# Work reordered around the first scores of a two-layer decoder, weight pieces fetched further ahead, and the first projection begun by passes

## The chip, the cores and the metric

The kernel runs on one core of one Trainium2 chip. The metric is the device time of one execution in microseconds (us). A core has five engines with instruction streams of their own: TensorE (PE, matrix products), VectorE (DVE), ScalarE (ACT), GpSimd (POOL) and SyncE (SP, which here only issues DMA transfers). They meet through semaphores: an instruction waits until a counter has reached a number, and raises another when it is done.

## The reference

Two layers over 1024 tokens of width 1024, all in float32. Layer 0 is latent attention (MLA) with 8 heads. Layer 1 is sparse attention (DSA): a small indexer scores all keys of a query, the 256 best are kept, and 8 heads in two groups of shared keys and values attend to these. Both have a gate z and add a per-layer embedding.

```python
q, k, v, q_idx, k_idx, w_idx, z = jnp.split(h @ w_in, DSA_SPLITS, axis=-1)
logits = jnp.einsum('bqhd,bkd->bqhk', qi, k_idx) * (IDX_DIM ** -0.5)
score = jnp.einsum('bqhk,bqh->bqk', jax.nn.relu(logits), wi * (IDX_HEADS ** -0.5))
score = jnp.where(causal[None], score, -jnp.inf)
_, idx = lax.top_k(score, top_k)             # 256 keys of each query
s = jnp.einsum('bqgrd,bqkgd->bqgrk', qb, k_sel) * scale
pr = jax.nn.softmax(s, axis=-1)
o = jnp.einsum('bqgrk,bqkgd->bqgrd', pr, v_sel)
out = (o * jax.nn.silu(z)) @ w_out
```

## The kernel before

Each float32 product is made as three products of a faster type (fp32r): every operand is split into a high and a low half, and PE adds the two mixed products (low of the one by high of the other) and high x high (lines L2090, L2091 and L2092 in one helper). ACT mostly makes high halves, DVE and POOL low ones. Weights come in pieces of 128 x 512: SP loads a piece into `raw`, POOL makes its high half `ring_hi` (L1411) and its low half `ring_lo` (L1414); the first few are split by ACT (L1552) and DVE (L1784). Semaphore `w_hi` counts high halves of those first pieces and `w0` low ones; `hi` and `lo` do so for the activations.

`plan()` writes one list of steps by hand; each engine then walks the whole list in that order and carries out its share of every step, so the list alone sets the order on every engine, SP's DMA issues included. A step knows the counts it must wait for. `ahead(chunk, job)` puts the weight piece of a coming projection among the jobs of the one before it: with job 0 two pieces, then one each.

The first projection of layer 0 works on four tiles of 128 tokens together. While its inputs arrive, PE runs WARM products on a tile of ones.

In layer 1 a chunk is a projection to 512 columns in eight jobs, one for each token tile. Chunks 3 and 4 make q (each job's result is rotated on DVE and stored to DRAM by SP), chunks 5 and 6 make z (16 jobs, z job 0 to 15; DVE multiplies by the row scale in L1853, ACT applies silu in L1610). During these jobs DVE and ACT also run the search that finds, for each query of the tiles 2 to 7, the value of the 256th best score: 32 rounds of one bit (`search`), ACT tallying some tiles (L1592) and DVE the others (L1993, L2001). Behind it come `last_step` and, in the order of the list SELECT = [6, 4, 7, 3, 5, 2], a `sel` for each of these tiles (L2039 to L2044 on DVE, L1602 on ACT), which settles ties among equal scores by a running count. POOL turns a selection into a mask (`mask_first`, `mask`).

`z_extra(k)` adds other work behind z job k: rounds of the search, one `sel` per job, the split of the first head's q and of the keys, the split of v (`v_split`: ACT copies 128 x 1024 in L1689, DVE makes the low half in L2082), and, behind job 14, the first two score blocks.

A score step S(qb) takes one query block of 128 of one head against its keys up to the diagonal: PE makes the scores, DVE adds the mask and takes the maximum (L2062), ACT the exponential (L1674), POOL the normalised weights (L1447), PE the transposes (L2329), ACT and DVE their halves (L1485, L1705), PE the products with v. Each head goes through its eight blocks in turn; the next head's q is transposed (L2155) at its fourth.

## Time and profile before

| | before |
|---|---|
| median of three runs | 1289.53 us (1289.3 to 1290.39) |
| profiled execution | 1288.91 us |
| its span, first to last instruction | 1287.0 us |
| PE busy | 1267.0 us (98%) |
| DVE, ACT, POOL busy | 813.2, 595.0, 510.1 us (63%, 46%, 40%) |
| mean granted TensorE clock | 0.999 of full |

The profiled execution is a run of its own, 1.91 us longer than its span, and views of the trace count time from the start of the span. PE's share is near the whole, so the time can fall only by little without taking products away. In a timeline a row is start, duration, engine, line, operation, output<-input, and in brackets how long the engine was idle just before and who released it.

### The profile page before, as it was taken

What the parts mean: (1) busy time and instruction counts of PE and PEld (TensorE: products, weight loads), DVE (VectorE), ACT (ScalarE), POOL (GpSimd) and SP (SyncE); (2) the same over time, 40 slices, a digit from 0 to 9 for tenths busy, and PEclk for the clock granted to TensorE, in tenths of its full rate; (3) what the DMA queues carried; (4) which work ended last, traced back from release to release, by engine and by line L of the source; (5) the groups of instructions that cost most, each with busy time, mean ns of one, the idle gap of its engine ahead of it and who ended that gap; (6) DMA issues with size and microseconds to landing.
All of it is one profiled execution on the core that took longest, in us unless ns stands there. A gap on an engine that the chain in (4) does not pass through costs nothing.

```text
span 1287.0 us, 19413 instructions
## 1 busy us (share of the span) xinstructions
PE 1267.0 (98%) x6735; PEld 1086.3 (84%) x6735; DVE 813.2 (63%) x1588; ACT 595.0 (46%) x1175; POOL 510.1 (40%) x691
## 2 busy tenths in 40 slices
PE   9999999999999999999999999999899999999997
PEld 7888889999998888888888887888789998888885
DVE  7444546555656636546888789989878776344234
ACT  8422145454444214213345566684666664124222
POOL 2541044554546632333410423232566657432201
PEclk9999999999999999999999999999999999999999
DMA  6232432121112432322321323243222212431123
GB/s 212 76 116 81 132 107 78 40 72 50 58 34 67 131 99 83 98 72 83 114 61 42 99 82 107 90 131 99 91 83 83 74 46 70 138 108 38 53 66 90
DMA packets 94655, 111.16 MB, mean 86 GB/s; under 512 B 10208, under 2 KB 56544, under 8 KB 94560
## 3 DMA queue, kind: packets, MB, share of 16 engines
q1 hardware_dynamic: 94560, 109.92, 27.8%
q8 instruction: 57, 0.93, 0.3%
q14 instruction: 38, 0.31, 0.1%
HBM read 78.96 MB, written 27.79 MB: 83 GB/s over the span
## 4 chain that ended last, share of the span: by engine, by line
PE 79%; DVE 13%; ACT 5%; issue 2%; DMA 0%; POOL 0%; DVEq 0%; POOLq 0%; SPq 0%; ACTq 0%
PE psum L2090 22%; PE psum L2092 22%; PE psum L2091 22%; PE psum L2329 5%; ACT psum L1592 4%; DVE gz L1985 3%; PE psum L2313 3%; DVE act_lo L1705 2%; PE psum L2297 2%; DVE p L1713 1%; DVE psum L1714 1%; PE psum L2155 1%; DVE cs L2040 1%; DVE bits_u L1993 1%; DVE bits_u L2001 1%
## 5 line engine op out<-in xcount | busy, mean ns | idle before, releaser
L2090 PE MATMUL psum<-act_hi,ring_lo 128*128 128x512 f32 x640 | 251.5, 393 | 1.7 <-POOL ring_lo L1414 0.7
L2092 PE MATMUL psum<-act_hi,ring_hi 128*128 128x512 f32 x640 | 249.3, 390 | 0.0
L2091 PE MATMUL psum<-act_lo,ring_hi 128*128 128x512 f32 x640 | 249.2, 389 | 0.0
L1411 POOL CAST ring_hi<-raw 128x512 fp32r<-128x512 f32 x120 | 80.2, 668 | 347.4 <-DMA raw<-in_dsa_w_in 175.7
L2090 PE MATMUL psum<-ring_hi,act_lo 128*128 128x512 f32 x432 | 169.0, 391 | 2.6 <-POOL ring_lo L1414 2.0
L2091 PE MATMUL psum<-ring_lo,act_hi 128*128 128x512 f32 x432 | 168.2, 389 | 0.0
L2092 PE MATMUL psum<-ring_hi,act_hi 128*128 128x512 f32 x432 | 168.2, 389 | 0.0
L1414 POOL TENSOR_TENSOR ring_lo<-raw,ring_hi 128x512 fp32r<-128x512 f32 x120 | 161.7, 1347 | 9.7
L1705 DVE TENSOR_TENSOR act_lo<-psum,act_hi 128x512 fp32r<-128x512 f32 (+2 forms) x228 | 125.0, 575 | 57.6 <-ACT act_hi L1485 31.2
L2090 PEld LDWEIGHTS psum<-act_hi,ring_lo 128*128 128x128 f32 x640 | 120.2, 188 | 27.6 <-DVE act_lo L1705 1.6
L2092 PEld LDWEIGHTS psum<-act_hi,ring_hi 128*128 128x128 f32 x640 | 120.1, 188 | 25.2
L2091 PEld LDWEIGHTS psum<-act_lo,ring_hi 128*128 128x128 f32 x640 | 120.3, 188 | 24.1
L1446 POOL TENSOR_TENSOR small<-small 128x1 f32<-128x1 f32 x128 | 70.2, 548 | 158.4 <-ACT p L1674 106.1
L2090 PE MATMUL psum<-act_hi,act_lo 128*128 128x256 f32 (+3 forms) x416 | 126.1, 303 | 0.6 <-DVE act_lo L1705 0.4
L1485 ACT ACTIVATE act_hi<-psum 128x512 fp32r<-128x512 f32 (+1 forms) x196 | 88.7, 491 | 79.1 <-PE psum L2329 78.4
L2091 PE MATMUL psum<-act_lo,act_hi 128*128 128x256 f32 (+3 forms) x416 | 122.9, 295 | 0.0
L2092 PE MATMUL psum<-act_hi 128*128 128x256 f32 (+3 forms) x416 | 122.6, 295 | 0.0
L1592 ACT ACTIVATE psum<-xr,bits_u 128x768 f32<-128x768 f32 (+2 forms) x96 | 97.2, 1013 | 51.2 <-DVE bits_u L2001 40.2
L2090 PEld LDWEIGHTS psum<-ring_hi,act_lo 128*128 128x128 f32 x432 | 81.1, 188 | 20.0 <-POOL ring_lo L1414 2.5
L2092 PEld LDWEIGHTS psum<-ring_hi,act_hi 128*128 128x128 f32 x432 | 81.1, 188 | 17.0
L2091 PEld LDWEIGHTS psum<-ring_lo,act_hi 128*128 128x128 f32 x432 | 81.1, 188 | 16.4
L1674 ACT ACTIVATE p<-p,small 128x896 f32<-128x896 f32 (+7 forms) x86 | 67.0, 780 | 42.3 <-DVE small L2054 31.7
(321 smaller groups left out, 2553.4 us busy)
## 6 DMA issues: line engine op xcount, KB each, us to landing
raw<-in_dsa_w_in SPq DMA_DIRECT2D x48, 256.0 KB, 3.1
gz<-z_scratch SPq DMA_DIRECT2D x16, 512.0 KB, 3.4
raw<-in_ple_w_gate SPq DMA_DIRECT2D x32, 256.0 KB, 3.2
raw<-in_mla_w_in SPq DMA_DIRECT2D x19, 256.0 KB, 3.1
xr<-in_x_t SPq DMA_DIRECT2D x16, 256.0 KB, 6.1
z_scratch<-gz SPq DMA_DIRECT2D x16, 256.0 KB, 2.0
raw<-in_mla_w_out SPq DMA_DIRECT2D x16, 256.0 KB, 3.4
p<-in_x_t SPq DMA_DIRECT2D x16, 256.0 KB, 3.0
```

The costliest lines, as they stand in the source:

```text
L1411: last = nc.gpsimd.tensor_copy(dst, src[:, c0:c0 + cols])
L1414: last = nc.gpsimd.tensor_tensor(dst, src[:, c0:c0 + cols], hi.bitcast(F32), ALU.subtract)
L1446: linked(nc.gpsimd.tensor_tensor(one_over, sm[:, n["ps"]:n["ps"] + 1], minus_one, ALU.pow))
L1485: nc.scalar.activation(dst, src, ACT.Copy).then_inc(sem["hi"], 1)
L1592: nc.scalar.activation(bank(6, (t + 1) * P), score_at(t), ACT.Sign, bias=u_cand.bitcast(F32)[:, i:i + 1], scale=-1.0, accum_out=cnt[:, i:i ...
L1674: nc.scalar.activation(rows[ps][:, 0:keys], rows[ps][:, 0:keys], ACT.Exp, bias=nb[:, ps:ps + 1], scale=-1.0, accum_out=sm[:, ps:ps + 1]).t ...
L1705: nc.vector.tensor_tensor(dst, src, hi.bitcast(F32), ALU.subtract).then_inc(sem["lo"], 1)
L1985: linked(nc.vector.tensor_scalar(gz[:, 0:(t + 1) * P], score_at(t), cand[:, i:i + 1], 0.0, ALU.is_lt, ALU.add, accum_out=cnt[:, i:i + 1]))
L2090: nc.tensor.matmul(dst, lhs(1), rhs(0), start=start, stop=False)
L2091: nc.tensor.matmul(dst, lhs(0), rhs(1), start=False, stop=False)
L2092: return nc.tensor.matmul(dst, lhs(0), rhs(0), start=False, stop=stop)
L2329: last = nc.tensor.transpose(bank(b)[:, i * P:(i + 1) * P], rows[n["ps"]][:, c:c + P], ident[:])
```

## The change

Five parts.

At the start, the load of the gain columns `gcol` goes from SP's queue to ACT's, nine warm-up products stand in place of eleven, and the first two of the eight reduction steps of the first projection go by passes: for the four token tiles first high x high, which needs no low half, then low activations x high weights, then high activations x low weights (`a` and `b` below are 1 where the low half of activation or weight is taken). Steps 2 to 7 are as before.

`ahead` gets a lead: in layer 1's q chunks and in the first z chunk, job 0 issues three pieces and the jobs behind it one each, two jobs ahead of use.

Of the work that `z_extra` adds, `sel` for tile 5 and the split of v move from ahead of z job 14's rest to behind the two first scores, joined there by `sel` for tile 2, which stood there already. The running count of the two last selections works in place in `gz`. The load of head 1's q from DRAM (`t2_load`) follows the split of v and moves with it.

The split of v is cut into `v_high` (ACT, 128 x 1024) and two `v_low` (DVE, 128 x 512 each). In head 1, where v of the second group is prepared, `v_high` stands at the sixth block (i = 5) and the halves of `v_low` at the seventh and eighth, where the whole split stood at the seventh.

POOL's `mask` waits for its own tile's selection, where it waited for all selections.

```diff
-WARM = 11
+WARM = 9
...
-    def ahead(chunk, job):
-
-        for d in ([0, 1] if job == 0 else [job + 1] if job + 1 < KD else []):
+    def ahead(chunk, job, lead=1):
+
+        for d in (range(lead + 1) if job == 0 else [job + lead] if job + lead < KD else []):
             w(chunk, d)
...
-                ahead(next_chunk(lay, i), job)
+                ahead(next_chunk(lay, i), job, 1 + lay)
...
-            ahead(next_chunk(1, i), t)
+            ahead(next_chunk(1, i), t, 2)
...
     def v_prep(g, ld, act_free):
-        s = add("v_split", {"hi": 1, "lo": 1}, g=g, ld=ld, act_free=act_free)
-        v_ready[g] = s.after["lo"]
-        return ("lo", s.after["lo"])
+        v_high(g, ld, act_free)
+        v_low(g, 0)
+        return v_low(g, 1)
...
-        if not bits and 8 <= k < 14 and after_bits:
+        if not bits and 8 <= k < 13 and after_bits:
...
-        if k == 13:
-            first_q["next"] = t2_load("q", 1, v_prep(0, first_q["v_ld"], now["a_full"]))
...
         if k == 14:
+            scores_begin = now["a_full"]
             for qb in order[:2]:
                 ps = att["n"] % 3
                 early.append((0, qb, e_step(s_step(1, 0, qb, max(first_q["ready"], k_ready[0]), first=True, mask=mask_made[qb])), ps))
-            kind, incs, kw = after_bits.pop(0)
-            add(kind, incs, **kw)
+            first_q["next"] = t2_load("q", 1, v_prep(0, first_q["v_ld"], scores_begin))
+            while after_bits:
+                kind, incs, kw = after_bits.pop(0)
+                add(kind, incs, **kw)
...
-            if i == 6 and h == 1:
-                rd = v_prep(1, ld2, act_free)
+            if i == 5 and h == 1:
+                v_high(1, ld2, act_free)
+            if i >= 6 and h == 1:
+                rd = v_low(1, i - 6)
...
-                if k == "start":
-                    sp.dma_start(gcol[:], in_cols).then_inc(sem["x_ld0"], 16)
...
-                    pool.wait_ge(sem["found"], s.before["found"])
+                    if t >= FULL:
+                        pool.wait_ge(sem["found"], SELECT.index(t) + 1)
...
+                if k == "start":
+                    act_e.dma_start(gcol[:], in_cols).then_inc(sem["x_ld0"], 16)
...
-                    eq, order = gz[:, 0:keys], (gz[:, CW:CW + keys] if t == FULL else cs[:, 0:keys])
+                    eq, order = gz[:, 0:keys], (gz if t in SELECT[-2:] else cs)[:, 0:keys]
...
-                        for d in range(KD):
+                        for d in range(2):
+                            pe.wait_ge(sem["hi"], n["parts"][d])
+                            pe.wait_ge(sem["w_hi"], n["w_ready"][d][1])
+                            for a, b in ((0, 0), (1, 0), (0, 1)):
+                                if a:
+                                    pe.wait_ge(sem["lo"], n["parts"][d])
+                                if b:
+                                    pe.wait_ge(sem["w0"], n["w_ready"][d][1])
+                                for one_of in n["group"]:
+                                    if d + a + b == 0:
+                                        bank_free(one_of)
+                                    nc.tensor.matmul(bank(one_of.banks[0]), act_at(a, d, one_of.n["job"] * P, P),
+                                                     w_at(b, buf, d, 0, CW), start=d + a + b == 0, stop=False)
+                        for d in range(2, KD):
```

On DVE, behind z job 13 (the first row in both; L1853 before is L1866 after), the order before is: select tile 5 (four rows), the low half of v, z job 14, the scores of blocks 6 and 7.

```order
L1853 TENSOR_TENSOR p<-psum,z_row 128x512 [waits z_st1,rb,a_full]
L2039 TENSOR_SCALAR gz<-xr,bits_u 128x768 [waits found]
L2040 SCALAR_TENSOR_TENSOR cs<-gz 128x768 [waits dve_chain]
L2042 SCALAR_TENSOR_TENSOR small<-cs,small 128x1 [waits sgn,dve_chain]
L2044 SCALAR_TENSOR_TENSOR xr<-cs,small,xr 128x768 [waits dve_chain]
L2082 TENSOR_TENSOR act_lo<-t,act_hi 128x2x512 [waits hi]
L1853 TENSOR_TENSOR p<-psum,z_row 128x512 [waits z_st0,rb,a_full]
L2062 ISA p,small<-psum,xr 128x896 [waits mk,a_full]
L2062 ISA small 128x1
L2062 ISA cs,small<-psum,xr 128x1024 [waits mk,a_full]
```

After, at the same place:

```order
L1866 TENSOR_TENSOR p<-psum,z_row 128x512 [waits z_st1,rb,a_full]
L1866 TENSOR_TENSOR p<-psum,z_row 128x512 [waits z_st0,rb,a_full]
L2075 ISA p,small<-psum,xr 128x896 [waits mk,a_full]
L2075 ISA small 128x1
L2075 ISA cs,small<-psum,xr 128x1024 [waits mk,a_full]
L2075 ISA small 128x1
L2096 TENSOR_TENSOR act_lo<-t,act_hi 128x512 [waits hi] x2
L2052 TENSOR_SCALAR gz<-xr,bits_u 128x768 [waits found]
L2053 SCALAR_TENSOR_TENSOR gz<-gz 128x768 [waits dve_chain]
L2055 SCALAR_TENSOR_TENSOR small<-gz,small 128x1 [waits sgn,dve_chain]
L2057 SCALAR_TENSOR_TENSOR xr<-gz,small,xr 128x768 [waits dve_chain]
L2052 TENSOR_SCALAR gz<-xr,bits_u 128x384 [waits found]
```

z job 14 and the two score blocks now stand first, v's low half comes behind them in two pieces, and selection 5 stands directly ahead of selection 2. The three rows of selection 2 that follow, z job 15 and the score of block 0 stand in the same order in both.

On ACT, from z job 13 on, the order before is (L1610 is silu, L1602 the selection's part, L1689 the high half of v, L1674 the exponentials of blocks 6 and 7):

```order
L1610 ACTIVATE p<-p 128x512 [waits zr]
L1602 ACTIVATE xr,small<-xr,bits_u 128x768 [waits found,thr]
L1689 ACTIVATE act_hi<-t 128x2x512 [waits a_full,t2_ld]
L1610 ACTIVATE p<-p 128x512 [waits zr]
L1674 ACT_TABLE_LOAD
L1674 ACTIVATE p,small<-p,small 128x896 [waits nb]
L1674 ACTIVATE cs,small<-cs,small 128x1024 [waits nb]
L1602 ACTIVATE xr,small<-xr,bits_u 128x384 [waits found,thr]
```

After:

```order
L1623 ACTIVATE p<-p 128x512 [waits zr] x2
L1687 ACT_TABLE_LOAD
L1687 ACTIVATE p,small<-p,small 128x896 [waits nb]
L1687 ACTIVATE cs,small<-cs,small 128x1024 [waits nb]
L1702 ACTIVATE act_hi<-t 128x2x512 [waits a_full,t2_ld]
L1615 ACTIVATE xr,small<-xr,bits_u 128x768 [waits found,thr]
L1615 ACTIVATE xr,small<-xr,bits_u 128x384 [waits found,thr]
```

The high half of v now stands behind both exponentials, and so does ACT's part of selection 5.

On PE, at the start of the program, the order before is:

```order
L2111 MATMUL psum<-ones_r 128x512 [waits ones]
L2111 MATMUL psum<-ones_r 128x512 x10
L2090 MATMUL psum<-ring_hi,act_lo 128x512 [waits w0,lo]
L2091 MATMUL psum<-ring_lo,act_hi 128x512
L2092 MATMUL psum<-ring_hi,act_hi 128x512
```

After, with four products of one kind (one for each tile) in two rows each:

```order
L2125 MATMUL psum<-ones_r 128x512 [waits ones]
L2125 MATMUL psum<-ones_r 128x512 x8
L2226 MATMUL psum<-ring_hi,act_hi 128x512 [waits w_hi,hi]
L2226 MATMUL psum<-ring_hi,act_hi 128x512 x3
L2226 MATMUL psum<-ring_hi,act_lo 128x512 [waits lo]
L2226 MATMUL psum<-ring_hi,act_lo 128x512 x3
L2226 MATMUL psum<-ring_lo,act_hi 128x512 [waits w0]
L2226 MATMUL psum<-ring_lo,act_hi 128x512 x3
```

The first product no longer waits for a low half, and the low weights are asked for eight products later.

## Rows read from the trace of the kernel before

**Rows 1.** The chain that ended last, first transposes of three heads: start, us, what.

```profile
953.04 0.88 PE psum L2329 x6
...
973.23 0.88 PE psum L2329 x6
...
991.81 0.88 PE psum L2329 x6
```

**Rows 2.** PE's waits from 754 to 913 us: total us, times, longest.

```profile
PE psum L2090 <- POOL ring_lo L1414: 2.8, 2, 2.0
```

**Rows 3.** DVE's waits from 754 to 913 us, same columns.

```profile
DVE bits_u L1993 <- ACT psum L1592: 5.0, 10, 1.6
```

**Rows 4.** PE's timeline from score block 6 to the next head's q.

```profile
910.44 0.39 PE L2090 MATMUL psum<-act_hi,kpe_lo 128*128 128x512 f32 x1
...
913.61 0.47 PE L2090 MATMUL psum<-act_hi,kpe_lo 128*128 128x512 f32 x1 [1.80 <-DVE p L1853]
...
923.15 1.09 PE L2329 MATMUL psum<-ident,cs 128*128 128x128 f32 x8 [0.42 <-POOL cs L1447]
...
924.55 1.09 PE L2155 MATMUL psum<-ident,t 128*128 128x128 f32 x8 [0.30 <-DVE act_lo L1705]
```

**Rows 5.** DVE's timeline from selection 5 to the score of block 0.

```profile
908.07 0.61 DVE L2039 TENSOR_SCALAR gz<-xr,bits_u 128x768 f32<-128x768 f32 x1
...
910.51 0.16 DVE L2042 SCALAR_TENSOR_TENSOR small<-cs,small 128x1 f32<-128x1 f32 x1
...
911.64 1.22 DVE L2082 TENSOR_TENSOR act_lo<-t,act_hi 128x1024 fp32r<-128x1024 f32 x1
912.78 0.68 DVE L1853 TENSOR_TENSOR p<-psum,z_row 128x512 f32<-128x512 f32 x1
...
915.27 1.22 DVE L2062 CUSTOM_DVE_ANT_0 cs<-psum,xr 128x1024 f32<-128x1024 f32 x1 [0.81 <-PE psum L2092]
...
918.49 1.25 DVE L2042 SCALAR_TENSOR_TENSOR small<-gz,small 128x1 f32<-128x1 f32 x1 [0.66 <-ACT xr L1602]
...
920.73 0.69 DVE L1853 TENSOR_TENSOR xr<-psum,z_row 128x512 f32<-128x512 f32 x1 [0.33 <-PE psum L2092]
923.50 0.29 DVE L2062 CUSTOM_DVE_ANT_0 p<-psum,ring_hi 128x128 f32<-128x128 f32 x1 [2.08 <-POOL ring_hi L1438]
```

**Rows 6.** ACT's timeline of the same stretch.

```profile
909.65 1.05 ACT L1689 ACTIVATE act_hi<-t 128x1024 fp32r<-128x1024 f32 x1
...
916.54 1.15 ACT L1674 ACTIVATE cs<-cs,small 128x1024 f32<-128x1024 f32 x1
...
921.45 0.63 ACT L1610 ACTIVATE xr<-xr 128x512 f32<-128x512 f32 x1 [1.77 <-DVE xr L1853]
...
924.38 0.40 ACT L1674 ACTIVATE p<-p,small 128x128 f32<-128x128 f32 x1
```

**Rows 7.** PE's timeline at the start.

```profile
1.33 4.31 PE L2111 MATMUL psum<-ones_r 128*128 128x512 f32 x11 [1.33 <-POOL ones_r L1386]
6.20 0.47 PE L2090 MATMUL psum<-ring_hi,act_lo 128*128 128x512 f32 x1 [0.56 <-DVE ring_lo L1784]
```

**Rows 8.** ACT's timeline at the start.

```profile
4.70 0.63 ACT L1552 ACTIVATE ring_hi<-raw 128x512 fp32r<-128x512 f32 x1
```

**Rows 9.** SP's timeline at the start, the issue of DMA transfers.

```profile
0.72 0.40 SPq L1226 DMA_DIRECT2D gcol<-in_in_cols  x1
1.17 0.42 SPq L1235 DMA_DIRECT2D xr<-in_x_t  x1
```

**Rows 10.** SP's timeline in chunk 4, the stores of two q jobs.

```profile
776.66 0.33 SPq L1313 DMA_DIRECT2D q_scratch<-p  x1
...
781.80 0.33 SPq L1313 DMA_DIRECT2D q_scratch<-p  x1
```

**Rows 11.** DVE's timeline in head 1, the low half of v.

```profile
954.59 1.41 DVE L2082 TENSOR_TENSOR act_lo<-t,act_hi 128x1024 fp32r<-128x1024 f32 x1 [0.82 <-ACT act_hi L1689]
```

**Rows 12.** One stretch: us, PE, PEld, DVE, ACT, POOL busy, PEclk, DMA share, GB/s.

```profile
1284.00:1285.00 1.00, 0.00 (x0) 0.00 (x0) 0.31 (x1) 0.00 (x0) 0.00 (x0) 0.81 0.40 123
```

More of the change, by code:

```diff
@@ L850, in v_prep, with v_high, v_low @@
     def v_prep(g, ld, act_free):
-        s = add("v_split", {"hi": 1, "lo": 1}, g=g, ld=ld, act_free=act_free)
-        v_ready[g] = s.after["lo"]
-        return ("lo", s.after["lo"])
+        v_high(g, ld, act_free)
+        v_low(g, 0)
+        return v_low(g, 1)
+    def v_high(g, ld, act_free):
+        v_hi[g] = add("v_high", {"hi": 1}, g=g, ld=ld, act_free=act_free).after["hi"]
+    def v_low(g, half):
+        v_ready[g] = add("v_low", {"lo": 1}, g=g, half=half, hi=v_hi[g]).after["lo"]
+        return ("lo", v_ready[g])
+    v_hi = {}
     def z_extra(k):
@@ L1224, in _ @@
                 k, n = s.kind, s.n
-                if k == "start":
-                    sp.dma_start(gcol[:], in_cols).then_inc(sem["x_ld0"], 16)
-                elif k == "small_loads":
+                if k == "small_loads":
                     sp.dma_start(frq[:], freqs.partition_broadcast(P)).then_inc(sem["const_ld"], 16)
@@ L1488, in _ @@
                 k, n = s.kind, s.n
-                if k == "last_half":
+                if k == "start":
+                    act_e.dma_start(gcol[:], in_cols).then_inc(sem["x_ld0"], 16)
+                elif k == "last_half":
                     act_e.wait_ge(sem["xadd"], n["ready"])
@@ L1685, in _ @@
                     nc.scalar.activation(in4(act_at(0, d, half * CW, CW)), og_at(d, half), ACT.Copy).then_inc(sem["hi"], 1)
-                elif k == "v_split":
+                elif k == "v_high":
                     act_e.wait_ge(sem["t2_ld"], n["ld"])
@@ L2079, in _ @@
                     split_lo(s, 0, in4(act_at(1, d, half * CW, CW)), og_at(d, half), in4(act_at(0, d, half * CW, CW)))
-                elif k == "v_split":
-                    dve.wait_ge(sem["hi"], s.after["hi"])
-                    nc.vector.tensor_tensor(v1_all(1, n["g"]), t2[:].rearrange("p (a b) -> p a b", b=CW),
-                                            v1_all(0, n["g"]).bitcast(F32), ALU.subtract).then_inc(sem["lo"], 1)
+                elif k == "v_low":
+                    dve.wait_ge(sem["hi"], n["hi"])
+                    at = (6 + n["half"]) * S + n["g"] * CW
+                    nc.vector.tensor_tensor(act[1][:, at:at + CW], t2[:, n["half"] * CW:(n["half"] + 1) * CW],
+                                            act[0][:, at:at + CW].bitcast(F32), ALU.subtract).then_inc(sem["lo"], 1)
         @block.tensor
@@ L2206, in _ @@
                             for one_of in n["group"]:
-                                if d == 0:
-                                    bank_free(one_of)
                                 t = one_of.n["job"]
                                 last = product(bank(one_of.banks[0]), lambda part: act_at(part, d, t * P, P),
-                                               lambda part: w_at(part, buf, d, 0, CW), d == 0, d == KD - 1)
+                                               lambda part: w_at(part, buf, d, 0, CW), False, d == KD - 1)
                                 if d == KD - 1:
```

## The prediction

> **What bounds the kernel now.** I read the page first: TensorE (PE) is busy for 1267.0 of the 1287.0 us span, so all that an edit can give back lies in 20 us of idle PE, and only a stretch in which PE waits can get shorter. The chain that ended last cuts the second layer into rounds of one head: the transposes that open a round start at 953.04, 973.23 and 991.81, so that the first of these rounds takes 20.19 us and the next 18.58 [rows 1]. Then I looked for PE's waits at the four places that the change touches.
>
> Layer 1's q and z projections, 754 to 913 us: PE waits there for the low half of a weight piece (POOL, ring_lo) twice, 2.8 us in all, longest 2.0 [rows 2]. VectorE (DVE) in the same stretch waits for nobody but ScalarE (ACT), 5.0 us in ten waits, each inside its own search rounds [rows 3]. So DVE's list of work (search rounds, rotations, selections) is the slow one, PE runs ahead of it, and PE is held at the end: before score block 7 it idles 1.80 us until DVE's multiply of z job 14 (L1853, 912.78 + 0.68 = 913.46) has freed the bank, and starts at 913.61 [rows 4, 5].
>
> The first scores and what stands behind them: DVE's order is select tile 5 (908.07), low half of v (911.64), z job 14 (912.78), scores of block 6 and 7 (second one 915.27), select tile 2, z job 15 (920.73), scores of block 0 (923.50) [rows 5]. ACT's order behind that is silu of z job 15 (921.45), the high halves of block 6, a table load, and the exponential of block 0 (924.38) [rows 6]. PE has transposed block 7 at 923.15 + 1.09 and then takes the next head's q at 924.55, waiting 0.30 for DVE [rows 4].
>
> The start: PE warms up with eleven products on a tile of ones (4.31 us from 1.33, 0.39 each) and takes the first true product at 6.20, released by DVE's ring_lo after 0.56 us idle [rows 7]. ACT made the high half of that weight from 4.70 to 5.33 [rows 8]. Ahead of all stands SP's issue of gcol (0.72), then the first x at 1.17 [rows 9].
>
> **The start's edits.** gcol leaves SP's queue, so each load behind it is issued 1.17 - 0.72 = 0.45 us earlier [rows 9]; on ACT, its issue stands where ACT has only a table load before x arrives. The first product now needs only high halves: 4.70 + 0.63 - 0.45 = 4.88 [rows 8]. Nine warm-up products end at 1.33 + 9 x 0.39 = 4.84 [rows 7]. With a semaphore's delay the first product starts at 5.0 and not 6.20: -1.2. The four passes of high halves are work enough to let the low halves, due 0.45 earlier as well, arrive. Bounds: 0, where the loads themselves arrive no earlier than now, and -1.3. Behind the start PE is ahead of its weights nowhere by enough to lose this again, so I carry it through.
>
> **Weight pieces two jobs ahead.** SP issues the piece behind a q store: 781.80 for one job, 776.66 for the job before [rows 10]. Two ahead puts it 5.14 us earlier, more than the longest wait of 2.0 [rows 2], so both waits go. I cost this at nothing: the same 2.8 us come back as longer waiting for DVE, which is the slow list up to 913 [rows 3]. Were that cover gone, it would give up to 2.8.
>
> **First scores ahead of selection 5, v and selection 2.** In before's clock: z job 14's multiply moves to 908.07, where selection 5 stood, and ends at 908.75 [rows 5]. Its product was done by 910.44, when block 6 starts on PE [rows 4], less the 2.8 now not lost, that is 907.6, so PE is no limit. Block 7 starts 0.15 later, 908.90 (now 913.61): the scores come 4.7 us earlier. DVE reads block 7 1.66 after PE's start and for 1.22 (913.61, 915.27) [rows 4, 5], to 911.8; ACT's exponential starts at once for 1.15, to 912.9; the high half of v takes 1.05 more there, to 914.0 [rows 6]. DVE stands idle for it some 2.2 us and makes two low halves, 1.25 in all by the one of 1.22 that stood at 911.64, to 915.25. Selection 5 takes 911.64 - 908.07 = 3.57, to 918.8. Selection 2 runs from behind block 7's scores (915.27 + 1.22, with the read-out) to 920.73, 4.24 us, of which 0.66 and 0.33 are waits and 1.1 is what one small instruction lost: 1.25 for a 128x1 that took 0.16 at 910.51 [rows 5]. Without these it is 2.15. So z job 15's multiply starts at 920.95 where it started at 920.73: +0.2. The small instructions of the two selections may both take 1.25, which makes it +2.4. I take +0.9, between one of the two at 1.25 (1.3) and none (0.2), nearer to the one. ACT's silu, the high halves of block 6, the table load and the exponential of block 0 follow in that order [rows 6], so this passes on to the first full head: **the scores are earlier and the work behind them is not**. On that small instruction, the Trainium skill says on the page "SBUF — State Buffer" (section "Who interferes with whom") that VectorE and GpSimd share one pair of ports under an exclusive lock held for a whole instruction, and that a VectorE instruction with two SBUF inputs can be blocked by a GpSimd one that reads SBUF. The 1.25 against 0.16 would agree with it; by that rule the two selections, now back to back beside GpSimd's normalising of blocks 6 and 7, would pay twice, the upper bound above.
>
> The mask of block 0 no longer holds DVE 2.08 us at 923.50, since GpSimd's `mask` waits for its own tile only. I cost that at nothing: the exponential of block 0 stands behind ACT's table load, and the scores were read at 923.79, ahead of 924.38 [rows 5, 6]. The load of head 1's q goes out behind the low half of v (915.3), well ahead of the head's fourth block, which reads it.
>
> **Head 1's v in three pieces.** The round that begins at 953.04 is 1.61 longer than the next [rows 1]. In it DVE waits 0.82 for ACT's high half and then works 1.41 on the low half in one piece [rows 11]. Now the high half is a block earlier, and the low half comes as two of about 0.65. The wait goes; the work remains. I take -0.65, bounds 0 (DVE and ACT have the same sum of work in that head) and -1.6, the whole excess.
>
> **What the gap does to the clock.** PE now has blocks 6 and 7 behind it 4.7 us earlier and comes to the q transposes at about 923.15 + 1.09 - 4.7 = 919.5, while DVE and ACT reach them at 924.55 or later [rows 4]: some 5 us with no or little work. The granted clock was 0.81 in a stretch at the end with no matmul in it [rows 12]. What such a gap costs stands in no row; from 0, to 2 us if the first 4 us behind it run half at the lower level of 1.2 GHz. I take +0.5, near nothing because before ran at full clock on either side of its idle pieces.
>
> **Sum**: -1.2 + 0.9 - 0.65 + 0.5 + 0 = -0.45. The profiled execution took 1288.91 us, its span 1287.0; so a span of 1286.55, an execution of 1288.46, and against the median of the three runs, which is 0.62 above the profiled one, **1289.1 us**. 0.2% is 2.6 us here, about what a measurement of this kernel can tell from no change: faster is below 1286.95, slower above 1292.1.
>
> **Rivals.**
> R1, faster. The mask's 2.08 us [rows 5] did end last, or ACT's order gives way, so that the 4.7 us of earlier scores are part kept: the stage gains 1.0 to 1.85 (the second is about the 1.80 that PE waited at 913.61), and head 1 gives its whole 1.6. With the start, -2.85 to -4.65: 1284.9 to 1286.7 us. For it: DVE has spare time behind the scores now. Against it: DVE's sum of work up to z job 15 is the same, and now contains a 2.2 us wait for ACT.
> R2, slower. The idle stretch before the q transposes is long enough that the granted clock falls, and stays at the lower level through the first P·V products behind it: 4 us of work at half speed, +4 in place of +0.5: 1292.6. It decides from a loss of 3.5 on. For it: a clock of 0.81 is seen with no matmul [rows 12]. Against it: the gap is not empty (z job 15 and block 0 fill part of it). The Trainium skill, "TensorE: Matmul & The Clock Gate" (Part 1), says that an array idle between bursts goes back to the half clock until work has been sustained again; by that rule this rival comes true if the gap is bare.
> R3, the change doesn't do what it says. The start is held by the loads, not by their issue or by the low halves, so that it gives half or nothing: 1289.7 to 1290.3.
>
> **Chances.** Forecast 0.60, R1 0.20, R2 0.12, R3 0.08. The forecast's own range, from bounds that are unlikely to fall on one side together, is 1287.6 to 1290.9. The full range leaves out the lower part of R1 and most of R2: 1285.9 to 1291.9. Faster: R1 and 0.05 of the forecast, 0.25. Slower: R2 and 0.03 of the forecast, 0.15. Same: 0.60.
>
> **What would show it.** The first true product at 5.0 on PE; no wait for ring_lo between 754 and 913, DVE's list there as long as now; block 7's scores starting near 907.7 (1.2 earlier than in before's clock); DVE's multiply of z job 15 within 2 us of 919.7, an idle PE ahead of the q transposes, and a granted clock of 1.00 in that gap; a first round of head 1 0.65 shorter. The forecast fails if the multiply comes before 918.7 (R1), if the clock dips (R2), or if the first product is later than 5.6 (R3).

## The result and the profile after

The changed kernel takes 1291.88 us in the median of 15 runs (1290.88 to 1293.32), beside 1289.3 us for the kernel before (15 runs): a ratio of 1.0019, 95% interval 1.0013 to 1.0026. That is slower by 2.6 us between the medians (2.5 by the ratio), just inside the 0.2% that was called no change, and on the side of zero that the forecast (1289.1) did not name.

The head of the page of the changed kernel's profile, and its clock in 40 slices:

```profile
span 1289.9 us, 19410 instructions
...
PE 1269.4 (98%) x6733; PEld 1088.5 (84%) x6733; DVE 816.5 (63%) x1590; ACT 595.1 (46%) x1175; POOL 514.6 (40%) x691
...
PEclk9999999999999999999999999999899999999999
```

One slice shows a granted clock below 9 tenths; it is the one that holds the first scores. DVE and POOL are busy 3.3 and 4.5 us longer than before with the same work.

The chain that ended last, at the places that answer to the last two of [rows 1]:

```profile
975.76 0.87 PE psum L2354 x6
...
994.35 0.88 PE psum L2354 x6
```

Six transposes are those of block 5, the sixth block of a head in both kernels' order; so these rows, and those of [rows 1], stand inside head 1, 2 and 3 and not at a head's opening. The distance from one to the next is a head's round all the same. They come at 975.76 and 994.35, where before had 973.23 and 991.81: +2.5 in both. So the difference arises ahead of that place in head 2, and from there the two kernels run alike, to within 0.1 us up to 1262 us. The start of PE, answering to [rows 7], and of ACT, answering to [rows 8]:

```profile
1.33 4.21 PE L2125 MATMUL psum<-ones_r 128*128 128x512 f32 x9 [1.33 <-POOL ones_r L1396]
...
5.34 1.31 PE L2226 MATMUL psum<-ring_hi,act_hi 128*128 128x512 f32 x4
```

```profile
3.79 0.72 ACT L1541 ACTIVATE act_hi<-xr,gcol 128x512 fp32r<-128x512 f32 x1 [1.35 <-DMA gcol<-in_in_cols]
4.42 0.61 ACT L1565 ACTIVATE ring_hi<-raw 128x512 fp32r<-128x512 f32 x1
```

The first true product comes at 5.34, 0.86 earlier. DVE's timeline from z job 13 on (x2 is z job 13 and 14 together), answering to [rows 5]:

```profile
908.21 1.28 DVE L1866 TENSOR_TENSOR p<-psum,z_row 128x512 f32<-128x512 f32 x2
909.88 1.09 DVE L2075 CUSTOM_DVE_ANT_0 p<-psum,xr 128x896 f32<-128x896 f32 x1 [0.39 <-PE psum L2106]
...
911.28 1.23 DVE L2075 CUSTOM_DVE_ANT_0 cs<-psum,xr 128x1024 f32<-128x1024 f32 x1 [0.30 <-PE psum L2106]
...
914.78 1.65 DVE L2096 TENSOR_TENSOR act_lo<-t,act_hi 128x512 fp32r<-128x512 f32 x2 [2.26 <-ACT act_hi L1702]
916.35 0.61 DVE L2052 TENSOR_SCALAR gz<-xr,bits_u 128x768 f32<-128x768 f32 x1
917.00 2.36 DVE L2053 TENSOR_TENSOR_SCAN gz<-gz 128x768 f32<-128x768 f32 x1
...
920.64 1.16 DVE L2052 TENSOR_SCALAR gz<-xr,bits_u 128x384 f32<-128x384 f32 x1
...
923.03 1.07 DVE L2057 SCALAR_TENSOR_TENSOR xr<-gz,small,xr 128x384 f32<-128x384 f32 x1
924.30 0.69 DVE L1866 TENSOR_TENSOR xr<-psum,z_row 128x512 f32<-128x512 f32 x1 [0.20 <-DVE xr L2057]
```

Block 7's scores reach DVE at 911.28, 4 us earlier than in [rows 5], and yet z job 15's multiply starts at 924.30, 3.57 later. What lies between: a wait of 2.26 for ACT's high half of v, and then v's low halves and two selections, in which several instructions take longer than their like in before. POOL's timeline shows who works beside them (L1424 is the low half of a weight piece, L1457 and L1458 normalise a block):

```profile
913.98 1.30 POOL L1424 TENSOR_TENSOR ring_lo<-raw,ring_hi 128x512 fp32r<-128x512 f32 x1
...
916.34 1.42 POOL L1458 TENSOR_SCALAR p<-p,small 128x896 f32<-128x896 f32 x1
...
919.81 1.78 POOL L1458 TENSOR_SCALAR cs<-cs,small 128x1024 f32<-128x1024 f32 x1
```

The scan at 917.00 and the 128x384 compare at 920.64 run while these do. PE stands idle for most of it; its timeline from the transposes of block 6 to those of the next q, and its clock in stretches of the same time (columns: stretch, us, busy PE, PEld, DVE, ACT, POOL, PEclk, DMA share, GB/s):

```profile
917.81 0.98 PE L2354 MATMUL psum<-ident,p 128*128 128x128 f32 x7 [0.84 <-POOL p L1458]
...
921.65 1.12 PE L2354 MATMUL psum<-ident,cs 128*128 128x128 f32 x4 [2.50 <-POOL cs L1458]
925.04 1.12 PE L2354 MATMUL psum<-ident,cs 128*128 128x128 f32 x4 [2.28 <-DVE xr L1866]
927.01 1.94 PE L2169 MATMUL psum<-ident,t 128*128 128x128 f32 x8 [0.85 <-DVE act_lo L1718]
```

```profile
920.00:921.00 1.00, 0.00 (x0) 0.00 (x0) 0.96 (x2) 0.00 (x0) 1.00 (x1) 0.79 0.00 0
921.00:931.00 10.00, 6.23 (x25) 5.42 (x26) 7.38 (x15) 5.90 (x13) 4.91 (x9) 0.51 0.27 88
931.00:932.00 1.00, 1.00 (x9) 0.91 (x8) 1.00 (x2) 0.07 (x1) 0.84 (x2) 1.00 0.93 246
```

The granted clock falls to its lower level at about 920.6, in the first idle stretch, and stays there until about 930.8. At first sight this is the slower rival R2, and near its price; the experiments say otherwise.

Where the time went is read best from four landmarks that every kernel has: DVE's first rotation of a q job, its multiply of z job 13, its multiply of z job 15, and PE's transposes of the next head's q in head 1 and in head 2. The stretches between their starts, in us:

| kernel | q rotation at | to z 13 | z 13 to z 15 | z 15 to q transposes in head 1 | to those in head 2 (head 1's round) |
|---|---|---|---|---|---|
| before | 753.53 | 153.95 | 13.25 | 24.36 | 20.19 |
| changed | 752.77 | 155.44 | 16.09 | 24.35 | 19.16 |
| difference | -0.76 | +1.49 | +2.84 | -0.01 | -1.03 |

They add up to +2.53. The first column is the start's edits, the second the stretch with the weight pieces, the third the first scores, the last the split of v in head 1.

### The profile page after: what moved, and what is told of

It reads as the page before. It is cut to its first block, busy times and chain, and to the rows that moved or that the text cites. A ratio compares the mean times of both kernels' runs of the same rounds, so it can differ in the third digit from the quotient of the medians.

```text
span 1289.9 us, 19410 instructions
## 1 busy us (share of the span) xinstructions
PE 1269.4 (98%) x6733; PEld 1088.5 (84%) x6733; DVE 816.5 (63%) x1590; ACT 595.1 (46%) x1175; POOL 514.6 (40%) x691
## 4 chain that ended last, share of the span: by engine, by line
PE 86%; DVE 8%; ACT 4%; issue 1%; DMA 0%; POOL 0%; DVEq 0%; POOLq 0%; ACTq 0%
PE psum L2104 24%; PE psum L2106 24%; PE psum L2105 24%; PE psum L2354 5%; PE psum L2338 3%; ACT psum L1605 3%; PE psum L2322 2%; DVE act_lo L1718 2%; PE psum L2169 1%; DVE gz L1998 1%; DVE cs L2053 1%; PE psum L2264 1%; PE psum L2151 1%; PE psum L2226 0%; ACT act_hi L1496 0%
## 5 line engine op out<-in xcount | busy, mean ns | idle before, releaser
L1424 POOL TENSOR_TENSOR ring_lo<-raw,ring_hi 128x512 fp32r<-128x512 f32 x120 | 162.0, 1350 | 9.7
L2104 PE MATMUL psum<-ring_hi,act_lo 128*128 128x512 f32 x424 | 165.8, 391 | 0.0
L2106 PE MATMUL psum<-ring_hi,act_hi 128*128 128x512 f32 x424 | 165.1, 389 | 0.0
L2105 PE MATMUL psum<-ring_lo,act_hi 128*128 128x512 f32 x424 | 165.0, 389 | 0.0
L1457 POOL TENSOR_TENSOR small<-small 128x1 f32<-128x1 f32 x128 | 72.6, 567 | 161.2 <-ACT p L1687 108.4
```

What stands on the lines that cost most here:

```text
L1424: last = nc.gpsimd.tensor_tensor(dst, src[:, c0:c0 + cols], hi.bitcast(F32), ALU.subtract)
L1457: linked(nc.gpsimd.tensor_tensor(one_over, sm[:, n["ps"]:n["ps"] + 1], minus_one, ALU.pow))
L2104: nc.tensor.matmul(dst, lhs(1), rhs(0), start=start, stop=False)
L2105: nc.tensor.matmul(dst, lhs(0), rhs(1), start=False, stop=False)
L2106: return nc.tensor.matmul(dst, lhs(0), rhs(0), start=False, stop=stop)
```

## The experiments

Each experiment's kernel is built from before or from the changed kernel. The ratio is to the kernel before on the same chip. The landmarks' table for all of them stands at the end of this section.

**The four parts alone.** Each of the four kernels is before with the hunks of one part of the diff: the start; `ahead` with its lead; the first scores with the split of v (and, with them, the selection's count in place and the mask that waits for its own tile only); the split of v in head 1.

> The kernel before with the start's edits alone (gcol on ScalarE's queue, nine warm-up products, two steps by passes). In the changed kernel the first layer's end and layer 1's first jobs stood 0.65 us earlier. Theory: those 0.65 us pass through to the end, 1288.6 (-0.65). Rival: VectorE's list up to 913 us takes them back, since it is set by ScalarE's tallies and not by TensorE: 1289.3 (0).

Measured: 1288.4 us (11 runs), ratio 0.9994 (0.9985 to 1.0002). The first product is at 5.22 and not at 6.20, and the q rotation 1.04 earlier; over the eight kernels with these edits (table below) the gain at that landmark runs from 0.07 to 1.04, and their mean is 0.7 under that of the seven without. Within each of the two groups this landmark differs by up to 1.0 us. DVE's list does not take it back. The size of the first theory fits; the interval alone does not exclude zero.

> The kernel before with layer 1's weight pieces two jobs ahead and nothing else. Theory: both waits of TensorE for ring_lo between 754 and 913 us go (2.8 us), but GpSimd's splits now fall on other instructions of VectorE, whose list gets about 1.4 us longer by z job 13, as it did in the changed kernel: +1.4, 1290.7. Rival as forecast: hidden, 0, 1289.3. Second rival: TensorE's waits did hold the end, -1 to -2.8.

Measured: 1291.89 us, ratio 1.0020 (1.0011 to 1.0028): slower by 2.6, twice what the theory said. DVE's list is 1.1 longer to z job 13 than in before, near the 1.4 expected. The rest is new. PE's one long wait, and the clock around it:

```profile
914.22 0.76 PE L2090 MATMUL psum<-act_hi,kpe_lo 128*128 128x512 f32 x1 [4.50 <-DVE p L1853]
```

```profile
909.00:912.00 3.00, 0.72 (x4) 0.37 (x2) 2.90 (x4) 2.30 (x4) 0.00 (x0) 1.00 0.23 87
912.00:913.00 1.00, 0.00 (x0) 0.00 (x0) 1.00 (x2) 0.00 (x0) 0.00 (x0) 0.78 0.00 0
913.00:919.00 6.00, 4.78 (x11) 3.80 (x12) 3.89 (x8) 3.63 (x5) 0.85 (x2) 0.50 0.56 175
```

Of the two waits for weights the longer one (2.0) is gone and the other stays, at 0.68. PE comes to block 7 2.1 us earlier, and DVE's multiply of z job 14, which it waits for there, 0.6 later (913.39): so 1.80 [rows 4] has become 4.50. In this wait the clock falls to 0.50, and block 7 and z job 15's product run at that. DVE then waits 2.05 for that product, where before it waited 0.33 [rows 5].

> The kernel before with the first scores ahead of selection 5, v's split and selection 2, and no other edit (v's split in three pieces, all three at the seventh block in head 1). Theory: this part alone costs, by VectorE's wait of 2.3 us for ScalarE's high half of v, instructions that share with GpSimd, and TensorE's clock at half behind its idle stretch: multiply of z job 15 some 3 us later, the granted clock at 0.5 for some 10 us, +3, 1292.3. Rival: what the changed kernel lost comes from the weight pieces; then this part costs +1 or less, 1290.3, and shows the clock at 1.00.

Measured: 1294.35 us, ratio 1.0038 (1.0024 to 1.0051): 5 us slower. DVE's multiply of z job 14 shows why it is more than the 3 expected:

```profile
906.23 0.68 DVE L1864 TENSOR_TENSOR p<-psum,z_row 128x512 f32<-128x512 f32 x1
911.06 0.69 DVE L1864 TENSOR_TENSOR p<-psum,z_row 128x512 f32<-128x512 f32 x1 [4.15 <-PE psum L2104]
```

DVE, without selection 5 to do, waits 4.15 for PE's product, because PE is behind: in this trace it has waited 1.93 for a weight at 786.95, and behind that wait it ran at half clock (a stretch, columns as above):

```profile
788.00:790.00 2.00, 2.00 (x6) 1.60 (x5) 1.90 (x6) 1.94 (x5) 0.00 (x0) 0.50 0.20 77
```

The half clock is, by estimate, 1.3 of the 4.15: from that wait to block 6 PE takes 123.91 us here and 122.63 in before, its second wait of 0.74 left out. So the part needs the two-ahead pieces, and with them (the changed kernel) both are gone, and DVE's wait with them.

> The kernel before with v's split of head 1 in three pieces, the high half at the sixth block, the low ones at the seventh and eighth; head 0's split stays in its place. Theory: head 1's round, 20.2 us, gets 1.0 shorter as in the changed kernel: 1288.3 (-1.0). Rival: VectorE and ScalarE have the same sum of work in the head, 0.

Measured: 1289.33 us, ratio 0.9996 (0.9987 to 1.0005). The trace has the expected 1.03 in head 1's round (19.16 against 20.19), and so has each of the other seven kernels with this edit; in the time it is not told from zero.

**The clock in the changed kernel.** 23 products on the tile of ones, as long as the gaps:

```diff
...
                 elif k == "split4":
+                    if len(filled) == 1:
+                        fill(3)
+                        filled.append(1)
...
                 elif k == "T":
+                    if n["lay"] and n["qb"] == 7 and not filled:
+                        fill(11)
                     pe.wait_ge(sem["pn"], n["pn"])
                     for j, b in enumerate(s.banks):
+                        if j and n["lay"] and n["qb"] == 7 and not filled:
+                            fill(9)
+                            filled.append(1)
                         bank_free(s, j)
```

> The changed kernel with 23 products on a tile of ones that nobody reads, put where TensorE idles: 11 ahead of block 7's transposes, 9 between their two banks, 3 ahead of the q transposes. They are as long as the gaps (0.23 us each). Theory: the granted clock stays at 1.00 from 920 to 931 us, where it was 0.50, and the q transposes and first blocks behind run at full clock: -1.1 to -1.8 against the changed kernel, a ratio to before near 1.0007. Rival: the clock costs nothing, because VectorE and ScalarE set the pace there: ratio as for the changed kernel, 1.0019 or more.

Measured: 1291.31 us, ratio 1.0019 (1.0009 to 1.0029). The clock did what it should:

```profile
917.00:921.00 4.00, 3.27 (x22) 2.85 (x21) 3.90 (x4) 1.20 (x1) 3.90 (x3) 1.00 0.46 131
921.00:931.00 10.00, 8.04 (x44) 6.01 (x43) 7.34 (x15) 5.41 (x12) 4.94 (x9) 1.00 0.24 81
```

and the time did not: from z job 13's multiply to that of z job 15 it is 16.00 (with the clock at 0.5 it was 16.09), and from there to the q transposes in head 1 24.31 (24.35). The intervals of the two times alone would allow a price of 1 us; the trace leaves 0.13. The theory that the clock cost 1 to 2 us in the changed kernel falls. Ten us at half clock cost nothing there: up to 927 PE waited for POOL and DVE (2.50, 2.28 and 0.85 in the changed kernel's rows above), and what it did behind that at half clock was not what held the others. In the filled kernel, at full clock, PE waits for DVE once more at that place:

```profile
930.22 0.30 PE L2369 MATMUL psum<-ident,p 128*128 128x128 f32 x1 [0.68 <-DVE act_lo L1718]
```

**The clock with the weight pieces alone.** The same means, 18 products ahead of block 7:

```diff
...
+                    if n["lay"] and n["h"] == 0 and n["qb"] == 7:
+                        fill([z for z in steps if z.kind == "proj" and z.n["lay"] and z.n["name"] == "z"][-1], 18)
                     bank_free(s)
```

> The kernel with the weight pieces alone (two jobs ahead) and 18 products on a tile of ones, 4.1 us at 0.23 each, into the bank that z job 15 takes next, put where TensorE waits 4.50 us for z job 14's multiply ahead of block 7. There the granted clock fell to 0.50 from about 912.8 to 919.2, and block 7 and z job 15's product behind it took 9.66 us from the multiply to the product's end where before takes 7.23. Theory: this clock is what the weight pieces cost; filled, the stretch is 7.2 again and the end 2.4 us earlier, a ratio to before of 1.0002 to 1.0005 where the pieces alone had 1.0020. Rival: as in the filled version of the changed kernel the clock costs nothing, VectorE's selection 2 sets the pace: 1.0020.

Measured: 1290.12 us, ratio 1.0005 (0.9996 to 1.0013), where the pieces alone had 1.0020. The clock's row is

```profile
912.00:919.00 7.00, 6.70 (x30) 5.21 (x29) 6.15 (x11) 4.16 (x6) 0.00 (x0) 1.00 0.48 145
```

and z job 13 to z job 15 is 13.18 against 15.67. Here the clock cost 2.5 us, since PE's product is what DVE waits for. The pieces' own cost, the longer list, stays.

**What GpSimd costs VectorE.** Two kernels leave work out: GpSimd splits one column in place of 512 of each of 24 weight pieces (layer 1's second q chunk and both z chunks).

```diff
+                    if k == "w" and n["src"] == "dsa_in" and n["c0"] in (CW, 2120, 2632):
+                        pairs = [[(w_at(part, n["buf"], n["d"], 0, 1), 0, 1)] for part in range(2)]
```

> The kernel before, in which GpSimd splits only one column of each of the 24 weight pieces of layer 1's second q chunk and the two z chunks (work left out, about 2 us each). Theory: VectorE's list of search, rotations and selections shares with these splits; its stretch from the first q rotation to z job 13's silu, 151.5 to 152.6 us in four traces with pieces one job ahead, gets 2 us or more shorter, and the 128x6 steps of the search come down from 190 to 300 ns in the mean to under 200. Rival: the list doesn't feel GpSimd: 152.

> The kernel with the weight pieces alone, with the same work left out. Theory: VectorE's stretch, 153.6 us with pieces two jobs ahead, comes to within 0.3 us of that of the kernel before with the same work left out, since GpSimd's splits were all that made the difference. Rival: two jobs ahead lengthens the list in another way (transfers, TensorE's earlier jobs), and 1 us or more of difference stays.

Measured from q rotation to z job 13 (starts, 1.4 more than the stretch that the expectation names): 149.03 us with pieces one job ahead and 149.09 with two, where with the whole splits it was 153.95 and 155.01. So the stretch is 4.9 us shorter without the splits in before, and 5.9 with two jobs ahead. That is not the whole of what the splits take from DVE. Without them PE never waits in this stretch, and DVE waits once for PE's product:

```profile
873.43 0.69 DVE L1855 TENSOR_TENSOR p<-psum,z_row 128x512 f32<-128x512 f32 x1 [1.98 <-PE psum L2094]
```

So PE sets the pace of both kernels up to there, and the likeness of 149.03 and 149.09 alone would prove little. DVE's own busy time (the third of the busy columns) between the two landmarks decides. One job ahead, with the splits and without:

```profile
753.53:907.48 153.95, 151.16 (x673) 124.65 (x673) 142.05 (x346) 100.12 (x178) 53.32 (x54) 1.00 0.33 103
753.96:902.99 149.03, 149.03 (x667) 123.63 (x666) 134.63 (x346) 99.82 (x178) 16.89 (x54) 1.00 0.33 106
```

Two jobs ahead, with and without:

```profile
753.08:908.09 155.01, 154.33 (x688) 127.31 (x686) 143.13 (x346) 100.07 (x178) 53.09 (x54) 1.00 0.32 102
753.39:902.48 149.09, 149.09 (x667) 123.67 (x667) 134.64 (x346) 99.82 (x178) 16.86 (x54) 1.00 0.33 106
```

It falls by 7.4 us in the one order and by 8.5 in the other, to the same 134.6. The lead's 1.1 us are in this busy time, and without the splits they are gone: the theory holds, and its rival (another way in which the lead lengthens the list) falls. DVE's groups of one small step of the search, 754 to 908 us, in before, in the changed kernel and in the one with one column (busy us, mean ns, idle before):

```profile
L1989 DVE TENSOR_SCALAR bits_u<-bits_u 128x6 uint32<-128x6 uint32 x24 | 4.7, 194 | 0.8
```

```profile
L2002 DVE TENSOR_SCALAR bits_u<-bits_u 128x6 uint32<-128x6 uint32 x24 | 6.4, 265 | 0.8
```

```profile
L1991 DVE TENSOR_SCALAR bits_u<-bits_u 128x6 uint32<-128x6 uint32 x24 | 4.1, 171 | 0.8
```

The step takes 171 ns without the splits. That the order decides how many of the search's instructions meet a split is argued from this; they were not counted one by one.

The changed kernel with the same taken out of the first scores' stage alone: one column for the normalising of block 6 and 7, the output projection's piece and three masks.

```diff
+            short = [s for s in steps if s.kind == "E" and s.n["lay"]][:2]
+            short += [s for s in steps if s.kind == "w" and s.n["src"] == "out1" and s.n["d"] == 2][:1]
+            short += [s for s in steps if s.kind == "mask"][:3]
...
```

> The changed kernel, in which GpSimd does one column each of: the normalising of block 6 and 7 of head 0, the piece of the output projection that it splits at 913.3, and the masks of block 0, 1 and 4 (work left out). VectorE's two low halves of v and selections 5 and 2 took 1.57, 4.29 and 3.66 us in the changed kernel, from 914.78 to z job 15's multiply at 924.30. Theory: GpSimd's instructions beside them hold them up; without these they take 1.25, 3.6 and 2.2 to 2.4, so the multiply comes 9.5 to 9.8 us behind z job 14's own end of scores rather than 11.8 (from 912.5), and the wait of 2.26 for ScalarE's high half of v stays as it is. Rival: the three stretches stay within 0.5 us of 9.5 in all, and something else than GpSimd stretches them.

```profile
915.61 1.30 DVE L2105 TENSOR_TENSOR act_lo<-t,act_hi 128x512 fp32r<-128x512 f32 x2 [2.26 <-ACT act_hi L1711]
916.83 0.61 DVE L2061 TENSOR_SCALAR gz<-xr,bits_u 128x768 f32<-128x768 f32 x1
917.48 1.76 DVE L2062 TENSOR_TENSOR_SCAN gz<-gz 128x768 f32<-128x768 f32 x1
...
920.52 0.42 DVE L2061 TENSOR_SCALAR gz<-xr,bits_u 128x384 f32<-128x384 f32 x1
...
922.98 0.69 DVE L1875 TENSOR_TENSOR xr<-psum,z_row 128x512 f32<-128x512 f32 x1 [0.20 <-DVE xr L2066]
```

From the low halves to the multiply it is 922.98 - 915.61 = 7.37 us where the changed kernel has 924.30 - 914.78 = 9.52: 2.15 us are GpSimd's neighbourhood, and the wait of 2.26 for ACT stays. The scan is back at 1.76 from 2.36, the compare at 0.42 from 1.16. The theory holds.

**Two repairs.** One takes the high half of v ahead of the scores, one moves the output projection's piece behind the selections, and a third does both.

```diff
+        if k == 13:
+            v_high(0, first_q["v_ld"], now["a_full"])
...
-            first_q["next"] = t2_load("q", 1, v_prep(0, first_q["v_ld"], scores_begin))
+            v_low(0, 0)
+            first_q["next"] = t2_load("q", 1, v_low(0, 1))
```

```diff
-        if k in (9, 11, 13):
+        if k in (9, 11):
             w(chunk_of(1, 7), k // 2 - 4)
...
+            w(chunk_of(1, 7), 2)
```

> The changed kernel with the high half of v (ScalarE) put ahead of the scores, with z job 13 as before, and only the low halves behind them. Theory: VectorE's wait of 2.26 us ahead of the low halves goes and z job 15's multiply comes that much earlier; -2.0 to -3 with less of the clock's fall, 1289.3. Rival: the exponentials come later by the copy's 1.04 and VectorE's selections meet GpSimd's normalising all the same: -0.5 or less, 1291.4.

> The changed kernel with one weight piece of the output projection, which GpSimd splits from 913.3 to 915.3 us, moved behind the two last selections. Theory: GpSimd normalises block 6 and 7 while VectorE waits for ScalarE, 2 us earlier, so block 7's transposes come earlier and the selections share less with GpSimd: -1 to -2, 1290.4. Rival: what holds is z job 15's multiply on VectorE, whose list is as long: 0, 1291.9.

> The changed kernel with both moves: high half of v ahead of the scores, the piece of the output projection behind the selections. Theory: z job 15's multiply comes 3 us or more earlier, no idle stretch of TensorE over 2 us, clock 1.00: -3 to -4.5, 1288. Rival: one of the two alone gives all there is, 1289.3.

Measured: 1291.38 us, ratio 1.0018 (1.0009 to 1.0027); 1291.59, 1.0025 (1.0015 to 1.0035); and 1290.54, 1.0007 (0.9998 to 1.0015). With the high half early DVE no longer waits 2.26, and z job 13 to z job 15 is 14.87 in place of 16.09: half of the wait comes back. From v's low halves to z job 15 DVE now takes 10.64 (922.89 - 912.25) where it took 9.52, as its selections meet more of GpSimd's work. The piece alone does nothing there (16.02). Both together give 14.13, still above the 13.25 of before, and the piece in its new place costs 0.5 to 1.0 behind z job 15 (24.85 and 25.31 to the q transposes, in place of 24.35). In time only the pair lies below the changed kernel, with intervals that just overlap (up to 1.0015 and from 1.0013), and it shows no gain over before.

**The parts that gain, joined.** The start's edits and head 1's split, without the other two parts.

> The start's edits and v's split of head 1 in three pieces, without the weight pieces and without the first scores moved. Theory: both gains add, -0.9 and -1.0: 1287.4, a ratio of 0.9985. Rival: head 1's gain was noise in its run (its median was 1289.33 against 1289.28): 1288.4, 0.9993.

Measured: 1287.96 us (11 runs) beside 1289.27, ratio 0.9995 (0.9986 to 1.0004). The lowest median of all kernels that do the whole work, and not told from before. In its profiled execution head 1's round is 19.15; the q rotation came only 0.08 earlier.

The landmarks of all kernels, starts of the same rows:

| kernel | q rotation at | to z 13 | z 13 to z 15 | z 15 to q transposes in head 1 | head 1's round |
|---|---|---|---|---|---|
| start alone | 752.49 | 153.30 | 13.22 | 24.29 | 20.18 |
| pieces alone | 753.08 | 155.01 | 15.67 | 24.27 | 20.19 |
| scores alone | 753.36 | 152.87 | 19.53 | 24.28 | 20.27 |
| head 1 alone | 753.77 | 154.02 | 13.33 | 24.29 | 19.16 |
| start and head 1 | 753.45 | 153.71 | 13.33 | 24.28 | 19.15 |
| pieces, filled | 754.04 | 155.50 | 13.18 | 24.38 | 20.18 |
| changed, filled | 753.46 | 155.37 | 16.00 | 24.31 | 19.15 |
| high half early | 752.59 | 155.43 | 14.87 | 24.46 | 19.16 |
| piece later | 752.64 | 154.15 | 16.02 | 24.85 | 19.16 |
| both moved | 752.74 | 155.58 | 14.13 | 25.31 | 19.16 |
| one column, one ahead | 753.96 | 149.03 | 13.25 | 24.29 | 20.19 |
| one column, two ahead | 753.39 | 149.09 | 13.25 | 24.36 | 20.18 |
| changed, one column in the stage | 752.81 | 156.24 | 13.93 | 24.33 | 19.15 |

## Why the prediction was wrong

**The step that failed first: "I cost this at nothing"**, of the weight pieces two jobs ahead. The argument that DVE's list is the slow one up to 913 us held: PE's 2.8 us of waits bought nothing. One of the two stayed at that, at 1.2 us. But the list was taken to stay as long as it was, and it did not: POOL's splits lie beside it, and moving them made it longer. Of the kernels with whole splits the five one job ahead have 152.87 to 154.02 us from q rotation to z job 13, mean 153.57; the eight two jobs ahead 154.15 to 156.24, mean 155.34. The edit costs about 1.8 us where the forecast had 0 (1.1 between before and the kernel with nothing else), and with the splits left out nothing of DVE's busy time. [rows 3] showed that DVE waited for nobody but ACT; it could not show that DVE's instructions were being held up while they ran, which counts as busy time.

**The term of +0.9 for the first scores measured +2.84.** Its mechanism was named rightly: the scores come earlier and the work behind them does not; the delay of z job 15's multiply (+3.57) reaches the heads unchanged. So were its rows: the idle DVE ahead of v's low halves was put at 2.2 and was 2.26, and the mask's 2.08 [rows 5] gave nothing. What was mis-sized is the sharing with POOL. The forecast allowed two small instructions 1.1 us each, took 0.7 of it, and had +2.4 as its upper bound; in the trace the long ones are v's low halves, a scan, a compare and the final merge of selection 2, 2.15 us in all by the kernel without POOL's work. Another 0.3 is a term of the sum itself: selection 2 was put at 2.15 without POOL beside it and takes 2.46 (920.52 to 922.98 in that kernel). The Trainium skill, on the page "SBUF — State Buffer" ("Who interferes with whom"), names among VectorE's instructions that contend with GpSimd those in a two-port mode as well as those with two SBUF inputs; the prediction told of the second kind only. The trace agrees with the wider rule in that the compare, with one full-width input, went from 0.42 to 1.16; the profile does not name the mode in which it ran.

**The start, -1.2, measured about -0.7.** The first product came at 5.34 and not 5.0. Two terms were off. The forecast let the weight's high half come as much earlier as its load was issued, 0.45, and so end at 4.88: it ended at 4.42 + 0.61 = 5.03, since ACT first makes the high half of x, and that began at 3.79, only 0.12 earlier than in before (by the row above, the load that it waited for last is that of gcol, on its new queue). And the warm-up was not nine elevenths of 4.31 [rows 7]: in this trace nine products took 4.21. In the kernel with the start alone they took 3.66, PE then waited 0.23 for that high half, and the first product came at 5.22; so the loads alone kept it from 5.0. What was gained there passed on to the first q rotation, as forecast.

**Head 1, -0.65, measured -1.03**, within its bounds: not only the wait of 0.82 [rows 11] went. The two low pieces, 0.68 each at 957.25 and 959.72, stand between other work of DVE; that this is where the other 0.2 comes from was not tried.

**The clock, +0.5: the step's price was wrong, in an instructive way.** The gap was there (919.2 to 927.0, with the eight transposes of block 7 in it) and the clock stood near 0.5 for 10 us. Yet the filled kernel shows a price of nothing. R2 named the fall and took for granted that half speed is paid for; it is paid only where PE's result is what the others wait for. That was so in the kernel with the pieces alone, where the same fall cost 2.5.

The sum by landmarks: -0.76 + 1.49 + 2.84 - 1.03 = 2.54, against -0.45. Term by term the forecast was off by +0.44 (start), -0.38 (head 1), -0.5 (clock), +1.49 (the list) and +1.94 (first scores): the last two make the difference. That 1291.88 still lies within the stated range, which ends at 1291.9, is luck: neither of the two was in the range's terms at its size. R1 did not occur. R3 did in part: its sign, a first product later than 5.6, did not come, but the loads did arrive later than their issue promised, and the start gave little over half of its 1.2.

The parts taken alone change the time by -0.9, +2.6, +5.1 and 0.0, in all 6.8, and joined by 2.5. The two costly parts repair each other: the pieces take away the long wait of PE, and the half clock behind it, that the scores alone pay for (4.15), and the scores fill the idle stretch of PE in which, with the pieces alone, the clock falls (4.50).

Left open: head 1's gain of 1.0 stands in eight traces but in no interval; and why the first rotation's start varies by up to 1.0 us between traces of kernels with the same start.

## What to carry to other kernels

A busy engine may be busy waiting inside its instructions: before moving an engine's work beside another's, compare the durations of the same instruction where the neighbour works and where it does not, and price the move with that. An engine that is behind cannot be helped by bringing its rival's work forward; ask what the earlier work will stand next to. A fall of the clock cost time here only where the slowed product was awaited, so look for who waits behind it before paying for filler products.

## What the runs showed of the hardware

POOL's splits of 24 weight pieces of 128x512 lengthened DVE's busy time beside them by 7.4 us of 142 in one order and 8.5 of 143 in the other. POOL's own instructions differ in length too: in the changed kernel the low half of a piece took 1.30 us at 913.98, where DVE stood idle for the first 0.8, and 2.08 at 904.21, beside DVE's selection:

```profile
904.21 2.08 POOL L1424 TENSOR_TENSOR ring_lo<-raw,ring_hi 128x512 fp32r<-128x512 f32 x1
```

Products on a tile of ones that nobody reads, put into an idle stretch of 4.5 us, kept the granted clock at 1.00 and took 2.5 us off the stretch behind it.
